# Hyena's inverse transform by even and odd times, with middle taps on ScalarE and an interleaved output product

**Profiler page.** One profiled execution on the slowest core, in us unless ns is written; L12 is line 12 of the kernel. 1 busy time (PEld: TensorE's weight loads), 2 busy tenths in 40 slices (PEclk: granted clock), 3 DMA queues, 4 the chain that ended last, 5 costly groups with the idle time before them and its releaser, 6 DMA issues.

```text
span 1451.1 us, 21804 instructions
## 1 busy us (share of the span) xinstructions
PE 1304.4 (90%) x9044; PEld 681.5 (47%) x9044; DVE 634.2 (44%) x1173; ACT 298.1 (21%) x505; POOL 60.2 (4%) x112
## 2 busy tenths in 40 slices
PE   5999788999999878888988999999999978988888
PEld 1445335754444424333435776874454433433334
DVE  5998861354333323222223788554433323222232
ACT  3236342411111111111112114031111111111110
POOL 0000780000000000000000000000000000000000
PEclk9999899999999999999998999989999999999999
DMA  9772974959999999999998771677999999999995
GB/s 383 265 175 74 173 267 184 405 220 375 423 424 423 426 429 428 427 429 426 424 424 299 301 288 44 280 285 277 382 425 424 420 429 432 426 428 426 429 426 236
DMA packets 50582, 502.76 MB, mean 346 GB/s; under 512 B 9324, under 2 KB 16236, under 8 KB 19820
## 3 DMA queue, kind: packets, MB, share of 16 engines
q1 hardware_dynamic: 49932, 499.18, 85.6%
q10 hardware_dynamic: 544, 2.10, 0.4%
HBM read 496.57 MB, written 4.69 MB: 345 GB/s over the span
## 4 chain that ended last, share of the span: by engine, by line
PE 67%; DMA 22%; DVE 5%; issue 2%; ACT 2%; SPq 1%; DVEq 0%; ACTq 0%
PE ps L716 63%; DMA arena<-in_w_experts 18%; DMA arena<-in_ada_w 4%; PE ps L1034 2%; PE ps L439 2%; ACT arena L1368 1%; DVE arena L1998 1%; SPq L483 1%; DVE arena L1825 0%; DVE arena L2174 0%; PE ps L769 0%; DVE arena L1838 0%; DVE arena L1701 0%; PE ps L981 0%; DVE arena L1844 0%
## 5 line engine op out<-in xcount | busy, mean ns | idle before, releaser
L716 PE MATMUL ps<-arena 128*32 128x512 f32 (+10 forms) x8224 | 1221.3, 485 | 128.1 <-issue 48.9
L716 PEld LDWEIGHTS ps<-arena 128*32 128x32 f32 (+5 forms) x8224 | 619.6, 130 | 714.3 <-issue 582.3
L1368 ACT ACTIVATE arena<-ps 128x512 f32<-128x512 f32 (+6 forms) x305 | 168.4, 552 | 922.8 <-PE ps L716 764.8
L1368 ACT ACTIVATE arena<-arena 128x256 f32<-128x256 f32 (+7 forms) x140 | 92.3, 681 | 165.1 <-DVE arena L2059 58.3
L2039 DVE SCALAR_TENSOR_TENSOR arena<-arena,ps 128x256 f32<-128x256 f32 x44 | 21.2, 481 | 237.7 <-ACT arena L1368 237.7
L2057 DVE CAST arena<-ps 128x512 bf16<-128x512 f32 x42 | 29.1, 692 | 165.3 <-PE ps L716 165.3
L1994 DVE COPY arena<-ps 128x512 f32<-128x512 f32 x44 | 30.4, 691 | 125.2 <-PE ps L716 125.2
L2027 DVE TENSOR_TENSOR arena<-arena 128x1024 bf16<-128x1024 f32 x42 | 51.5, 1226 | 37.3 <-ACT arena L1368 37.0
L1034 PE MATMUL ps<-arena 128*128 128x128 f32 x352 | 52.8, 273 | 0.0
L2059 DVE TENSOR_TENSOR arena<-ps,arena 128x1024 f32<-128x1024 f32 x42 | 51.4, 1225 | 1.4
L706 POOL MEMSET arena<- 128x1 f32 x2 | 0.2, 100 | 1200.3 <-PE ps L1034 1200.3
(11 more groups left out here) (230 smaller groups left out, 476.7 us busy)
## 6 DMA issues: line engine op xcount, KB each, us to landing
arena<-in_w_experts SPq DMA_DIRECT2D x76, 3072.0 KB, 20.8
arena<-in_w_experts SPq DMA_DIRECT2D x52, 2048.0 KB, 18.1
arena<-in_w_experts SPq DMA_DIRECT2D x52, 1024.0 KB, 15.2
arena<-in_ada_w SPq DMA_DIRECT2D x40, 1024.0 KB, 6.7
arena<-in_hy_w_in SPq DMA_DIRECT2D x6, 2048.0 KB, 11.2
arena<-in_ada_w SPq DMA_DIRECT2D x4, 2048.0 KB, 22.1
arena<-in_w_shared SPq DMA_DIRECT2D x2, 3072.0 KB, 10.4
arena<-in_hy_w_out SPq DMA_DIRECT2D x1, 4096.0 KB, 12.1
```

What stands on the lines that cost most here:

```text
L716: return pe.matmul(out, lhsT, rhs, start=start, stop=stop, skip_group_check=skip)
L1368: return act.activation(out, in_, func, **kw)
```

**Starting point.**

| quantity | value |
|---|---|
| median of 3 runs | 1453.64 us |
| span of the profiled execution | 1451.1 us |
| TensorE busy | 1304.4 us (90%) |
| VectorE busy | 634.2 us (44%) |
| ScalarE busy | 298.1 us (21%) |
| queue q1, share of the 16 DMA engines' span | 85.6% |
| chain that ended last: TensorE / DMA / VectorE / ScalarE | 67% / 22% / 5% / 2% |
| mean granted TensorE clock | 0.969 |

**Reference program.**

```python
def bidir_long_conv(z, h_fwd, h_bwd):
    ...
    zf = jnp.fft.rfft(z.astype(jnp.float32), n=2 * L, axis=1)
    cf = jnp.fft.rfft(circ, axis=0)
    return jnp.fft.irfft(zf * cf[None], n=2 * L, axis=1)[:, :L]

def hyena_mixer(h, w_in, conv_w, conv_b, f_w1, f_b1, f_w2, f_b2, f_w3, f_freq, bias, w_out):
    p = h @ w_in
    pp = jnp.pad(p, ((0, 0), (pad, pad), (0, 0)))
    p = sum(pp[:, j:j + L] * conv_w[j] for j in range(SHORT_CONV)) + conv_b
    x0, x1, v = jnp.split(p, 3, axis=-1)
    h_fwd, h_bwd = hyena_filter(L, f_w1, f_b1, f_w2, f_b2, f_w3, f_freq)
    z = (v * x1).astype(jnp.float32)
    z = bidir_long_conv(z, h_fwd, h_bwd) + bias.astype(jnp.float32) * z
    y = x0 * z.astype(x0.dtype)
    return y @ w_out

# in the layer
x = x + g1 * mix
h = modulate(rmsnorm(x), sh2, sc2)
x = x + g2 * moe(h, ...)
```

**Patch.** The inverse matrices keep one set of 128 frequencies, with the 256 times put in the order even, odd. The spectral product is followed by a sum and a difference of the two frequency sets, so that each output channel tile takes four products of 128 columns where it took four of 256. `filtered` is cut into the reading of the transform (`filtered_ends`) and the product. The four middle taps of each projection piece are computed by ScalarE, out of PSUM behind the plain evictions. The output product of the first four input tiles stands between the two inverse transforms, and the VectorE work that it needs (`convolved`) stands ahead of the second spectral product and the sixth short filter.

```diff
@@ -1287,12 +1287,17 @@
                     last.then_inc(sem("zs_mm"), 1)
 
             def convolve(c):
+
                 for j in range(4):
-                    for w, (mat, src) in enumerate((("ic", YR), ("is", YS))):
-                        for k in range(2):
-                            last = mm(ps[:, 2 * (1 - c) + j // 2, (j % 2) * L:(j % 2 + 1) * L], src[:, k, (4 * c + j) * P:(4 * c + j + 1) * P], hcst(mat)[:, k],
-                                      w == 0 and k == 0, w == 1 and k == 1)
+                    for b in range(2):
+                        a = (j % 2) * L + b * P
+                        for w, (mat, src) in enumerate((("ic", YR), ("is", YS))):
+                            last = mm(ps[:, 2 * (1 - c) + j // 2, a:a + P], src[:, b, (4 * c + j) * P:(4 * c + j + 1) * P], hcst(mat)[:, 1, b * P:(b + 1) * P],
+                                      w == 0, w == 1)
                     last.then_inc(sem("conv_mm"), 1)
+
+            def mixed(j, k):
+                return mm(ps[:, 4 + j // 2, (j % 2) * L:(j % 2 + 1) * L], hyo[:, k, j * P:(j + 1) * P], zt[:, k], j % 2 == 0 and k == 0, k == KD - 1, skip=True)
 
             for k in range(KD):
                 pe.wait_ge(sem("squared"), 12 + k + 1)
@@ -1343,19 +1348,24 @@
             pe.wait_ge(sem("Y_ready"), 1)
             pe.wait_ge(sem("yh_terms"), KD + 1)
             convolve(0)
+            pe.wait_ge(sem("hyo_in"), 16)
+            pe.wait_ge(sem("spectrum_read"), 4)
+            for k in range(4):
+                pe.wait_ge(sem("yh_ready"), k + 1)
+                for j in range(KD):
+                    mixed(j, k)
             pe.wait_ge(sem("hyp_evicted"), 6)
             pe.wait_ge(sem("Y_ready"), 2)
             convolve(1)
-            pe.wait_ge(sem("hyo_in"), 16)
-            for k in range(4):
+            for k in (4, 5):
                 pe.wait_ge(sem("yh_ready"), k + 1)
                 for j in range(KD):
-                    mm(ps[:, 4 + j // 2, (j % 2) * L:(j % 2 + 1) * L], hyo[:, k, j * P:(j + 1) * P], zt[:, k], j % 2 == 0 and k == 0, False, skip=True)
+                    mixed(j, k)
             for j in range(KD):
-                for k in range(4, KD):
+                for k in (6, 7):
                     if j == 0:
                         pe.wait_ge(sem("yh_ready"), k + 1)
-                    last = mm(ps[:, 4 + j // 2, (j % 2) * L:(j % 2 + 1) * L], hyo[:, k, j * P:(j + 1) * P], zt[:, k], False, k == KD - 1, skip=True)
+                    last = mixed(j, k)
                 last.then_inc(sem("mix_mm"), 1)
             moe_pe(1)
 
@@ -1581,8 +1591,11 @@
                 if n >= 2:
                     act.wait_ge(sem("conv_done"), n - 1)
                 for hb in range(2):
-                    ins = f(pp[:, n % 2, 2 * hb:2 * hb + 2].rearrange("p i t -> p (i t)"), ps[:, 2 * (1 - n % 2) + hb, :], ACT.Copy)
-                    if hb == 0:
+                    ch(f(pp[:, n % 2, 2 * hb:2 * hb + 2].rearrange("p i t -> p (i t)"), ps[:, 2 * (1 - n % 2) + hb, :], ACT.Copy))
+                for j in range(4):
+                    c = 4 * HYP[n] + j
+                    ins = f(short(c), ps[:, 2 * (1 - n % 2) + j // 2, (j % 2) * L:(j % 2 + 1) * L], ACT.Identity, scale=col("convw", 24 + c), bias=col("convb", c))
+                    if j < 3:
                         ch(ins)
                     else:
                         ch.then(ins, "hyp_evicted")
@@ -2137,21 +2150,37 @@
                     ins = tt(H[:, 1, half], *((even, odd) if w == 0 else (odd, even)), SU)
                     ch(ins) if c == 0 else ch.then(ins, "spectrum_read")
 
-            def filtered(c):
-
-                half = slice(c * 512, (c + 1) * 512)
+            def filtered_ends(c):
+
                 for w, Z in enumerate((ZR, ZS)):
                     dve.wait_ge(sem("odd_copied"), 4 + 2 * c + w + 1)
                     even, odd = ps[:, 4 + 2 * w, :], odd_part[w]
                     ch(tt(Z[:, 0], even, odd, AD))
                     ins = tt(Z[:, 1], *((even, odd) if w == 0 else (odd, even)), SU)
                     ch(ins) if w == 0 else ch.then(ins, "spectrum_read")
-                ch(tt(YR[:, :, half], ZR, HR[:, :, half], M))
-                ch(tt(ytmp, ZS, HS[:, :, half], M))
-                ch(tt(YR[:, :, half], YR[:, :, half], ytmp, SU))
-                ch(tt(YS[:, :, half], ZR, HS[:, :, half], M))
-                ch(tt(ytmp, ZS, HR[:, :, half], M))
-                ch.then(tt(YS[:, :, half], YS[:, :, half], ytmp, AD), "Y_ready")
+
+            def filtered(c):
+
+                half = slice(c * 512, (c + 1) * 512)
+                yr_, ys_ = YR[:, :, half], YS[:, :, half]
+                ch(tt(ytmp, ZR, HR[:, :, half], M))
+                ch(tt(yr_, ZS, HS[:, :, half], M))
+                ch(tt(ytmp, ytmp, yr_, SU))
+                ch(tt(yr_[:, 0], ytmp[:, 0], ytmp[:, 1], AD))
+                ch(tt(yr_[:, 1], ytmp[:, 0], ytmp[:, 1], SU))
+                ch(tt(ytmp, ZR, HS[:, :, half], M))
+                ch(tt(ys_, ZS, HR[:, :, half], M))
+                ch(tt(ytmp, ytmp, ys_, AD))
+                ch(tt(ys_[:, 0], ytmp[:, 0], ytmp[:, 1], SU))
+                ch.then(tt(ys_[:, 1], ytmp[:, 0], ytmp[:, 1], AD), "Y_ready")
+
+            def convolved(j):
+
+                dve.wait_ge(sem("conv_mm"), j // 2 * 2 + 2)
+                by_time = zt[:, j].rearrange("p (t b) -> p t b", b=2)
+                sums = ps[:, 2 * (1 - j // 4) + j % 4 // 2, (j % 2) * L:(j % 2 + 1) * L].rearrange("p (b t) -> p t b", b=2)
+                ch(stt(by_time, sums, hns[:, j:j + 1], by_time, M, AD))
+                ch.then(tt(zt[:, j], zt[:, j], x0[:, j], M), "yh_ready")
 
             def short_filters(n):
 
@@ -2159,7 +2188,6 @@
                 for j in range(4):
                     c = 4 * HYP[n] + j
                     p_in, o = pp[:, n % 2, j], short(c)
-                    ch(ts(o, p_in, col("convw", 24 + c), col("convb", c), M, AD))
                     ch(stt(o[:, 1:L], p_in[:, 0:L - 1], col("convw", c), o[:, 1:L], M, AD))
                     ins = stt(o[:, 0:L - 1], p_in[:, 1:L], col("convw", 48 + c), o[:, 0:L - 1], M, AD)
                     ch(ins) if j < 3 else ch.then(ins, "conv_done")
@@ -2185,10 +2213,8 @@
             ch(dve.memset(row_pick[:, 2 * GROUP - 2:2 * GROUP - 1], 1.0))
             modulation_sum(0)
             dve.wait_ge(sem("fw_in"), 16 * 18)
-            for name, odd_sign in (("ic", -1.0), ("is", 1.0)):
-                near, far = (hcst(name)[:, k].rearrange("p (t b) -> p b t", b=2) for k in range(2))
-                for b, sign in enumerate((-odd_sign, odd_sign)):
-                    ch(ts(far[:, b], near[:, b], sign, None, M))
+            for name in ("ic", "is"):
+                ch(dve.tensor_copy(hcst(name)[:, 1].rearrange("p (b t) -> p b t", b=2), hcst(name)[:, 0].rearrange("p (t b) -> p b t", b=2)))
             for n in range(4):
                 short_filters(n)
                 if n < 2:
@@ -2202,19 +2228,20 @@
             filter_ends(0)
             filter_ends(1)
             short_filters(4)
+            filtered_ends(0)
             filtered(0)
             dve.wait_ge(sem("modc_ready"), 2)
             ch(tt(modc[:, 64:], modc[:, 64:], col("ada_b", 128, 64).rearrange("p (c m) -> p c m", m=2), AD))
             ch(ts(mod[:, 1, 4], mod[:, 1, 4], 1.0, None, AD))
+            filtered_ends(1)
+            dve.wait_ge(sem("yh_terms"), KD + 1)
+            ch(dve.reciprocal(hns, hns))
+            for j in range(4):
+                convolved(j)
             filtered(1)
             short_filters(5)
-
-            dve.wait_ge(sem("yh_terms"), KD + 1)
-            ch(dve.reciprocal(hns, hns))
-            for j in range(KD):
-                dve.wait_ge(sem("conv_mm"), j // 2 * 2 + 2)
-                ch(stt(zt[:, j], ps[:, 2 * (1 - j // 4) + j % 4 // 2, (j % 2) * L:(j % 2 + 1) * L], hns[:, j:j + 1], zt[:, j], M, AD))
-                ch.then(tt(zt[:, j], zt[:, j], x0[:, j], M), "yh_ready")
+            for j in range(4, KD):
+                convolved(j)
             for j in range(KD):
                 dve.wait_ge(sem("mix_mm"), 8 + j // 2 * 2 + 2)
                 stt(xT[:, j], ps[:, 4 + j // 2, (j % 2) * L:(j % 2 + 1) * L], scol(1, 2, j), xT[:, j], M, AD).then_inc(sem("x_mixed"), 1)
```

**Effect.** Change in run time: +0.87%.

The kernel after took 1468.55 us, the median of 4 runs (1466.34 to 1469.36), against 1453.76 us for the kernel before: a ratio of 1.0087 (95% interval 1.0063 to 1.0110). It is slower by 14.8 us by the medians and by 12.7 us by the ratio, whose interval stands for 9 to 16 us; the ratios in this text are those on record and not quotients of the medians. The prediction was 1458.5 us, with 1462.5 as its upper bound. The profiled execution has a span of 1464.5 us, against 1451.1.

A forecast was written before the change was run, and what follows sets the result against it. TensorE was taken to pace the Hyena stage, with the router behind it held by its small loads queued behind expert weights. 1453.6 us plus 5 us of later router start gave about 1458.5 us, range 1452.0 to 1462.5.

The forecast's parts named there:

- The shorter inverse transform takes 6.3 us off TensorE: Inverse transforms on TensorE: 64 records of 256 columns at 0.23 us become 64 of 128 at 0.13 us, about 6.3 us off.
- The middle taps on ScalarE lie twice on the path, 2.1 us each: ScalarE, ahead of the modulation copy and the square root TensorE waits for: four taps at 0.54 us, 2.1 us each time.
- The output product ends about 2 us earlier, near 948: TensorE ahead of the router: first inverse transform starts near 911, output product ends about 2 us earlier, near 948.
- the case in which the small loads do not wait: Router's small loads need not wait for large ones: 2 us gain remains, about 1450.5 us; faster by over 0.3% given 0.12.
- The sixth short filter ends near 931.5 us: Sixth short filter, now behind four tiles' gate work and a spectral product: ends near 931.5 instead of 918.4, releasing expert weights.
- The small loads land near 963 us, about 31.5 us behind the issue of the large ones: Router's small loads, queued behind 12.6 MB in flight until about 962: land near 963, router starts some 5 us later.
- The sum: Whole kernel: 1453.6 us before plus 5 us of later router start gives about 1458.5 us.
- Interleaving itself brings TensorE nothing, as it waited for nothing there: TensorE in the Hyena stage: interleaving gains it nothing, since it had no wait there to fill.
- The strongest rival: Rival in the follow-up runs: taps and clock are the whole cause, taps on VectorE restore 1454 us or below; no chance given.

**Why the prediction was right in direction and wrong in size.**

The main cause of the slower time is a queue. The change delays the end of the sixth short filter, and with it the issue of 12.6 MB of shared and expert weights, from 918.4 to 936.1 us of the span. The router's three small loads stand behind these weights in one queue and the last of them lands at 972.2 us, so that TensorE idles 15.79 us, and the whole expert layer behind the router, an unchanged 492 to 493 us, moves back by 14.8 us. The prediction had this path. What failed in it are two terms of its sum, when the short filter ends and how long the small loads take behind the large ones, and its claim that TensorE itself would end 2 us earlier. Two runs show it from both sides: the kernel before with nothing changed but the issue of the large loads, some 20 us later, took 1472.5 us against 1455.2; the kernel after with the small loads issued ahead of the large ones took 1456.9 against 1455.2.

- **The shorter inverse transform takes 6.3 us off TensorE.** Right. From the first inverse transform to the last product ahead of the router, TensorE took 41.1 us instead of 48.1, which is 7.0 us less. At full clock a record of 128 columns takes 0.12 us (3.81 us for 32), against the 0.13 us that was assumed.
- **The middle taps on ScalarE lie twice on the path, 2.1 us each.** Right in mechanism, short in size. The taps read from PSUM and took 0.59 us each (2.36 us for four), where 0.54 had been read from a group of ScalarE that works from SBUF; the two waits of TensorE grew by 2.4 us each. What was left out is the clock behind them. The 8 records behind the first wait took 6.18 us instead of 3.7 at clocks of 0.50 to 0.63 of full speed; before, behind a wait of 0.94 us, the clock was 1.00. The first inverse transform took 5.83 us at 0.50 to 0.74, where its 32 records at the assumed 0.13 us make 4.1. The Trainium skill, "TensorE: Matmul & The Clock Gate", Part 1, states that TensorE runs at 1.2 GHz when idle and at 2.4 GHz when busy; the 0.50 granted behind both waits agrees. How much of the clock a wait costs was not fixed by its length: behind the same wait of 1.45 us the clock was 0.69 over 3.4 us in the kernel before, and with the split transform alone the 32 records took 3.81 us, at full clock.
- **The output product ends about 2 us earlier, near 948.** This failed. Counted from the last modulation products, the first inverse transform began after 42.7 us instead of 35.4, a loss of 7.3 us (4.8 of longer waits, 2.5 of slower products between them) where 4.3 was forecast. With 7.0 us saved behind it, TensorE's last product ahead of the router ended 0.3 us later than before, and the mixed output was complete 1.5 us later (81.3 against 79.8 us, by the issue of the router's weights that it releases). The kernel after with the small loads issued first shows the same: 1456.9 against 1455.2 us, and not the gain of some 2 us or more that the prediction gave for the case in which the small loads do not wait.
- **The sixth short filter ends near 931.5 us.** This was a mis-sized term. It ended at 936.1 in an execution whose second layer began 0.4 us earlier, so it came 5.0 us later than forecast. The 2.5 us of the slow transform, 0.5 us of the two longer waits and 1.7 us of the slow first inverse transform make up 4.7 of these; 4.2 of the 5.0 are slower products at a lower clock, which the sum had left out.
- **The small loads land near 963 us, about 31.5 us behind the issue of the large ones.** This was the second mis-sized term. The router started 36.2 us behind that issue, both in the kernel after and in the kernel before with only its large loads held. The large loads took the 30.5 us that was assumed (30.4). Behind them 1 us was left for the small ones, about what their 0.48 MB take at the mean rate; they took 5.7 us. The kernel before could have told: there they needed 4.6 us from the first issue (951.08) to the last landing (952.23 + 3.5), with no large load ahead of them.
- **The sum.** Predicted +5 us, measured +14.8: 5.0 us of the gap are the later short filter, 4.7 us the slower small loads. Since the router waited for its loads and not for TensorE, every us of either went straight into the time.
- **"Interleaving itself brings TensorE nothing, as it waited for nothing there."** This held for the kernel before, but not for one with the split transform. With the split alone, the taps back on VectorE and nothing interleaved, TensorE waited 7.85 us for the second, longer spectral product, and the kernel came out at 1.0014 of before. Split and interleaving together, with the taps back on VectorE and the small loads issued first, reached 0.9971 (0.9950 to 0.9991).

The strongest rival, that the taps and the clock behind them are the whole cause, fell: with the taps back on VectorE the kernel still took 1465.6 us against 1455.2. The costs do not simply add. Undoing the interleaving alone, the taps alone or the order of the loads alone gave back 12.6, 6.7 and 14.1 us of the 14.8 in the traces, because each of them shortens or removes the same wait. By the ratios it was 8.6, 1.3 and 12.2 us, and for the taps the intervals overlap, so their share is shown by one trace alone: that of the fastest of five executions, with 8.1 us of loss where the medians give about 10. The five spread over 9 us; the kernel before spread over 12 us in 20 executions beside them. What also stays open is whether the small loads are held by their place in the queue or by the rate that the large ones take: they landed only after the large ones had ended, but no run gave them a queue of their own.

**What to carry to other kernels.**

When a change moves work on an engine that is off the critical path, look for the transfers that this work releases, and for what is issued behind them in the same queue. Small loads that a serial stage waits for belong ahead of bulk loads that have slack; here that order was worth 12 to 14 us at the cost of a wait on one more semaphore. Size a small transfer by its own time from issue to landing in the trace, not by its bytes. Where a wait of TensorE grows, leave room in the range for a slower clock behind it: behind the wait that grew from 0.94 to 3.33 us the same 8 records took 5.4 to 6.5 us in three kernels, instead of 3.7.

**What the runs showed of the hardware.**

- 0.48 MB of small loads behind 12.6 MB of large ones took 5.7 us from the end of these to the last landing. For the first 3 us of it the rate was 185 GB/s, against 430 before and 452 after.
- A wait of TensorE of 3.33 us was followed by 1.9 us at 0.50 of full speed and 4.3 us at 0.63; a wait of 0.94 us in the same place left the clock at 1.00. The 2.4 us of longer waiting cost another 2.5 us of slower products.
- The length of a wait did not settle the clock behind it. Behind 1.45 us the clock was 0.69 over 3.4 us in one kernel and full in another; behind 2.1 us it was 0.60 in one kernel and 1.00 in another.
- ScalarE took 0.59 us for 128x256 values from PSUM with scale and bias, and 0.54 us for the same shape from SBUF with a scale.
